# A mixture-of-experts block on one core: twelve weight places in one loop, stacked outputs, and a last expert by column halves

## The chip, the cores and the metric

The kernel runs on one core of one Trainium2 chip. The metric is the device time in microseconds (us) of one execution. The kernel before takes 1091.3 us, the median of 3 runs (1091.21 to 1091.57).

## The reference, cut to what matters

There is one sequence of 256 tokens of width 1024, all in float32. A mixing front (causal pooling, indexed sparse attention, gates, an output projection) makes `x`. The larger part of the work is the mixture of 32 experts behind it:

```python
logits = h @ w_router + b_router
top_vals, top_idx = top_k(logits, 4); gates = softmax(top_vals)
combine = sum(one_hot(top_idx, 32) * gates[..., None])
for e in range(32):
    gu = h @ w1[e] + b1[e]                   # w1[e]: 1024 x 2048
    g_, u_ = min(gu[:, :1024], 7), clip(gu[:, 1024:], -7, 7)
    act = g_ * sigmoid(1.702 * g_) * (u_ + 1)
    out += combine[:, e] * (act @ w2[e] + b2[e])   # w2[e]: 1024 x 1024
return rmsnorm(x + out, final_norm)
```

The weights of one expert are 12 MB, those of all 32 are 384 MB, and each is read once.

## The kernel before

Each expert serves up to 64 slots. TensorE gathers the 64 tokens of an expert with a 0/1 matrix `pick`, multiplies them by `w1` (eight steps of the contraction, L1503), VectorE and ScalarE form the activations (L1020 to L1035, L677), TensorE turns them (L1533) and multiplies by `w2` (four steps, L1552). The result `y` is split into a high part (`ysh`, ScalarE, L692) and a low part (`ysl`, VectorE, L1052), and after each second expert it is scattered back to the tokens, weighted, with three multiplications for each quarter of the output: high by high, high by low, low by high (L1144 to L1146). Every instruction of TensorE stands in one order, written out by hand, and a wait in that order holds everything behind it.

The weights come in chunks of 2 MB, six to an expert: four of `w1`, two of `w2`. The SP queue issues all the loads. A load may go out when the place in SBUF that it fills has been used; TensorE counts used half chunks in the semaphore `chunks_used`, and SP waits for that count. There are 11 places of 2 MB. Experts 0 to 11 are written out one after the other with these places; experts 12 to 27 run in a loop of four experts (L420, L1566) that sees the same memory as four places of 4 MB (`quad`, L418); experts 28 to 31 are written out again with eight places of 2 MB. The last expert (`last_expert`, L1436) has its `w2` loaded by column halves and parts of its loads cut into 1 MB (L430 to L434).

Two smaller loads matter here. `b2s`, the second bias, is loaded among the first expert weights (L410). `gfin`, the gain of the last norm, is loaded into all 128 partitions (512 KB, L412) in the middle of the run, when its place in SBUF is last used, and is read at the very end (L1106).

Of the kernel before, what the change touches and what calls it, by code (L numbers as in the profile page):

```python
# [28 lines left out]
P = 128  # L29
# [10 lines left out]
F = D  # L40
# [26 lines left out]
PLACES = 11  # L67
GROUP = 4
GROUPS = NE // GROUP
PAIRS = NE // 2  # L70
QUADS = 4
TURNS = GROUP * STEPS // 4 // QUADS
FIRST = 3


K_ID, K_TRI, K_ONE, K_IOTA, K_FOLD, K_BAND = 0, 128, 256, 384, 448, 488
# [5 lines left out]
def hybrid_block(nc, x, x_cols, w_idx, w_front, pool_w, pool_scale, rel_bias,  # L82
                 ffn_norm, ffn_cols, w_router, b_router, w12, w2_last, b1, b2, final_norm, consts, bucket_hot, out):
# [6 lines left out]
    with ctx:  # L90
# [19 lines left out]
        hs = new("hs", TB * D).rearrange("p (b d) -> p b d", b=TB)  # L110
        cst = new("cst", K_BAND)
        ident, tri = cst[:, K_ID:K_ID + P], cst[:, K_TRI:K_TRI + P]
        ones, iota1 = cst[:, K_ONE:K_ONE + P], cst[:, K_IOTA:K_IOTA + SLOTS]
        fold = cst[:, K_FOLD:K_FOLD + NE + 1]
        o_gffn = top[0]
        top[0] += D
        gcol = new("gcol", KD)
        ysh = nc.alloc_sbuf_tensor_at("ysh", [P, D], f32r, offset=base + 4 * o_gffn)[:, :].rearrange("p (c n) -> p c n", c=2)
        o_wr = top[0]
        wr = new("wr", KD * NE).rearrange("p (k e) -> p k e", k=KD)  # L120
        br = new("br", NE)
        pscale = new("pscale", 4)
        wiT = new("wiT", SEQ)[DI:DI + NIH, :]
        wi = new("wi", TB * NIH).rearrange("p (b i) -> p b i", b=TB)
# [6 lines left out]
        rs8 = stat[:, 48:50]  # L131


        o1 = top[0]
        r1 = new("r1", 5632)
        o_rt = top[0]
        rt = new("rt", 1536)
        bu = new("bu", HALF, f32r)
        idle = at("idle", top[0] - HALF, HALF)
# [11 lines left out]
        top[0] = o_xs + CHUNK  # L151
# [4 lines left out]
        qT = r1[:, 0:1024].rearrange("p (b t) -> p b t", b=4)  # L156
        kT = r1[:, 1024:2048].rearrange("p (b t) -> p b t", b=4)
        mTh = at("mTh", o1, KD * SEQ, f32r).rearrange("p (k t) -> p k t", k=KD)
        mTl = at("mTl", o1 + 2304, KD * SEQ, f32r).rearrange("p (k t) -> p k t", k=KD)
        xT = r1[:, 2304:4352].rearrange("p (k t) -> p k t", k=KD)  # L160
# [6 lines left out]
        vv = r1[:, 2304:3328].rearrange("p (b c) -> p b c", b=2)  # L167
        logit = r1[:, 3328:4096].rearrange("p (r s) -> p r s", r=2)
        prob = r1[:, 4096:4864].rearrange("p (r s) -> p r s", r=2)
        pT = r1[:, 4864:5632].rearrange("p (r s) -> p r s", r=2)  # L170
        rbc = r1[:, 4864:5120]
        diag = r1[:, 5120:5376].rearrange("p (b t) -> p b t", b=TB)
        hot = r1[0:BUCKETS, 4096:4096 + SEQ]
        table = r1[0:BUCKETS, 4352:4352 + NH]


        parts = r1[:, 0:256]
        b2s = r1[0:2 * NE, 512:1024]
        xgT = [r1[:, o:o + 1024].rearrange("p (k s) -> p k s", k=KD) for o in (1024, 2304)]
        gTh = at("gTh", o1 + 2048, SEQ, f32r)  # L180
        gTl = at("gTl", o1 + 5248, SEQ, f32r)
        gclip = r1[:, 3328:3840]
        act = r1[:, 3840:4352]
        actT = gclip
        bg = at("bg", o1 + 4352, HALF, f32r)
        assert o1 - o_wr >= HALF
        ysl = [at("ysl0", o1, HALF, f32r), at("ysl1", o_wr, HALF, f32r)]
        combT = r1[0:2 * NE, 4864:5120]
        ranker = at("ranker", o1 + 4864, 2 * P, f32r)
        sel = at("sel", o1 + 5504, P, f32r)  # L190
        iota_r = r1[:, 5184:5248]
# [7 lines left out]
        band = rt.rearrange("p (m t) -> p m t", t=P)  # L199
        mixh = at("mixh", o_hs, 1024, f32r).rearrange("p (g t) -> p g t", g=4)  # L200
        mixl = at("mixl", o_hs + 1024, 1024, f32r).rearrange("p (g t) -> p g t", g=4)
        gfin = at("gfin", o_bias, D)
        lg = rt[:, 0:80].rearrange("p (b e) -> p b e", b=2)
        lgt = rt[:, 80:160].rearrange("p (b e) -> p b e", b=2)
        top8 = rt[:, 160:176].rearrange("p (b e) -> p b e", b=2)
        rep8 = rt[:, 176:192].rearrange("p (b e) -> p b e", b=2)
        emask_r = at("emask", o_rt + 192, 2 * NE, f32r).rearrange("p (b e) -> p b e", b=2)
        emask = emask_r.bitcast(f32)
        eexp = rt[:, 256:320].rearrange("p (b e) -> p b e", b=2)
        comb = rt[:, 320:386].rearrange("p (b e) -> p b e", b=2)  # L210
        posn = rt[:, 386:454].rearrange("p (b e) -> p b e", b=2)
        cmax = rt[0:1, 454:455]
        uclip = rt[:, 464:976]
        b1s = rt[:, 464:1488].rearrange("p (i n) -> p i n", i=2)
        pick = rt[:, 976:1232].rearrange("p (b s) -> p b s", b=TB)
        gpick = rt[:, 1232:1488].rearrange("p (b s) -> p b s", b=TB)
        spill = [rt[:, 464:976], rt[:, 976:1488], r1[:, 1024:1536], r1[:, 1536:2048]]
        count = at("count", o_rt + 456, 1, i32, 1)
        gT2 = at("gT2", o_bias + D, SEQ)
        yl = [at(f"yl{c}", o_bias + D + SEQ + c * HALF, HALF) for c in range(2)]  # L220
        junk = at("junk", o_xs, TB * D).rearrange("p (b d) -> p b d", b=TB)
# [27 lines left out]
        quad_loaded = [sem(f"quad_loaded{i}") for i in range(QUADS)]  # L249
# [7 lines left out]
        gfin_loaded = sem("gfin_loaded")  # L257
# [30 lines left out]
        gpick_ready, gT_done, gT_ready = sem("gpick_ready"), sem("gT_done"), sem("gT_ready")  # L288
# [4 lines left out]
        gT_low = sem("gT_low")  # L293
        b1_high, b1_split = sem("b1_high"), sem("b1_split")
        tail_loaded = [sem(f"tail_loaded{i}") for i in range(2)]
        gT2_done, gT2_ready, out_ready = sem("gT2_done"), sem("gT2_ready"), sem("out_ready")
        scaled_ready = sem("scaled_ready")
        half_sig, half_act, half_done, half_ready = sem("half_sig"), sem("half_act"), sem("half_done"), sem("half_ready")
# [5 lines left out]

        END = FIRST * GROUP * CHUNKS
        first = [*o_early, o_hT, o_bias, o_gates, o_att, o_att + CHUNK, o_split, o_split + CHUNK, o_xs]
        assert len(first) == PLACES and o_ring == o_att + SLOT and o_split == o_att + 2 * CHUNK
        place = [at(f"place{i}", off, CHUNK) for i, off in enumerate(first)]
        quad = [at(f"quad{i}", o_quads + 2 * i * CHUNK, 2 * CHUNK) for i in range(QUADS)]


        order = [c % PLACES for c in range(END - 2 * QUADS)] + [0, 1, 2, 3, 6, 7, 8, 9]
        plan = []
        for c, i in enumerate(order):
            uses = [n for n in range(c) if order[n] == i]
            plan.append((i, len(uses) + 1, uses[-1] if uses else None))
        halves = plan[END - 2 * QUADS:]
        slots = [(first[halves[2 * n][0]] - o_quads) // (2 * CHUNK) for n in range(QUADS)]
        assert sorted(slots) == list(range(QUADS))
        for n, (i, _, _) in enumerate(halves):  # L320
            assert first[i] == o_quads + (2 * slots[n // 2] + n % 2) * CHUNK
        gain_free = 2 * (1 + max(c for c, i in enumerate(order) if first[i] == o_bias))
# [17 lines left out]
        def _(sp):  # L340
# [20 lines left out]
            for use in range(3, N_PIECES // 2):  # L361
# [13 lines left out]
                elif use == 17:  # L375
                    sp.dma_start(wr, w_router.rearrange("(k p) e -> p k e", p=P)).then_inc(router_loaded, 16)
                    sp.dma_start(br, b_router.partition_broadcast(P)).then_inc(router_loaded, 16)
                    sp.dma_start(gcol, ffn_cols).then_inc(router_loaded, 16)
                elif use == 18:
                    sp.wait_ge(pool_done, 2)  # L380
                    sp.dma_start(b1s, b1.rearrange("i p n -> p i n")).then_inc(b1_loaded, 16)
# [17 lines left out]
                ((piece_used, N_PIECES),),  # L399
                ((x_ready, 4),),  # L400
            )
            for c in range(5, END):
                if c < PLACES:
                    for signal, n in former_use[c - 5]:
                        sp.wait_ge(signal, n)
                else:
                    sp.wait_ge(chunks_used, 2 * plan[c][2] + 2)
                chunk(c // CHUNKS, c % CHUNKS, place[plan[c][0]], chunk_loaded[plan[c][0]])
                if c == PLACES - 2:
                    sp.dma_start(b2s, b2).then_inc(b2_loaded, 16)  # L410
# [3 lines left out]
            def load_group(r, g):  # L414
                for c in range(TURNS * QUADS):
# [4 lines left out]
            with sp.Fori(FIRST, GROUPS - 1) as g:  # L420
                load_group(0, g)
# [16 lines left out]
            with sp.If(most > SLOTS):  # L438
                with sp.Fori(1, ROUNDS) as r:
                    with sp.Fori(0, GROUPS) as g:  # L440
                        load_group(r, g)
# [1219 lines left out]
```

## Time and profile before

| | before |
|---|---|
| median of 3 runs | 1091.3 us |
| profiled execution | 1090.87 us |
| its span, first to last instruction | 1089.1 us |
| TensorE busy | 93% |
| VectorE, ScalarE busy | 30%, 18% |
| data moved | 437.88 MB |
| granted TensorE clock, mean | 0.996 |

A span is what lies between the first and the last instruction; 1.8 us of the profiled execution lie around it. A busy TensorE counts the modelled time of overlapping matmuls, so 93% does not say that it sets the time. The chain of work that ended last runs 70% over TensorE and 25% over loads; for a kernel whose loads run without a pause that share alone doesn't name the bound, and the reader needs the moved bytes by stretch as well.

### The profile page before, as it was taken

How to read it: one execution, taken by the hardware profiler on the slowest of the kernel's cores; microseconds unless marked ns; L12 is line 12 of the kernel's file. 1: busy time of each engine (PE TensorE's matmuls, PEld its weight loads, DVE VectorE, ACT ScalarE, POOL GpSimd, SP SyncE). 2: the span in 40 equal slices, each digit the busy share in tenths (PEclk: the TensorE clock that was granted, in tenths of full speed). 3: DMA queues.
4: the chain of work that ended last, by engine and by line, in shares of the span. 5: the costliest groups of instructions: out<-in, count | busy, mean ns of one | idle time of the engine just before them, and what ended most of it. 6: DMA issues, size and time to landing. Idle time of an engine off the chain costs nothing.

```text
span 1089.1 us, 12200 instructions
## 1 busy us (share of the span) xinstructions
PE 1014.5 (93%) x4997; PEld 499.4 (46%) x4997; DVE 328.4 (30%) x724; ACT 201.3 (18%) x343; POOL 10.8 (1%) x14
## 2 busy tenths in 40 slices
PE   8999999999999999999989998888989898999897
PEld 7987786434343434343434343434343343434343
DVE  5867575222222222222222222112121211222223
ACT  6456743101110111011101110001010100101012
POOL 0000020000000000000000000000000000000000
PEclk9999999999999999999999999999999999999999
DMA  8686669999999999999999999999999999999994
GB/s 339 272 347 251 257 258 382 397 431 431 430 431 429 431 431 431 430 434 430 437 428 437 428 438 428 438 428 438 428 438 428 438 428 438 428 428 431 430 427 194
DMA packets 29143, 437.88 MB, mean 402 GB/s; under 512 B 4552, under 2 KB 5232, under 8 KB 7088
## 3 DMA queue, kind: packets, MB, share of 16 engines
q1 hardware_dynamic: 28816, 436.80, 94.6%
q8 instruction: 29, 0.48, 0.2%
q10 hardware_dynamic: 288, 0.52, 0.1%
q14 instruction: 10, 0.08, 0.0%
HBM read 436.26 MB, written 2.11 MB: 403 GB/s over the span
## 4 chain that ended last, share of the span: by engine, by line
PE 70%; DMA 25%; DVE 2%; issue 1%; ACT 1%; SPq 0%; ACTq 0%; DVEq 0%
PE bank L1503 28%; DMA quad<-in_w 22%; PE bank L1552 14%; PE bank L1144 6%; PE bank L1145 5%; PE bank L1146 5%; PE bank L1390 3%; DMA place<-in_w 3%; PE bank L1446 1%; PE bank L1346 1%; PE bank L1533 1%; PE bank L1467 1%; DMA ring<-in_w_idx 1%; PE bank L1512 0%; PE bank L1474 0%
## 5 line engine op out<-in xcount | busy, mean ns | idle before, releaser
L1503 PE MATMUL bank<-quad,r 128*64 128x512 f32 x1024 | 228.0, 598 | 29.4 <-DMA quad<-in_w 29.4
L1503 PE MATMUL bank<-place,r 128*64 128x512 f32 x960 | 210.7, 594 | 4.4 <-DMA place<-in_w 4.4
L1503 PEld LDWEIGHTS bank<-quad,r 128*64 128x64 f32 x1024 | 75.7, 138 | 172.0 <-issue 155.3
L1021 DVE TENSOR_SCALAR r<-bank 128x512 f32<-128x512 f32 x32 | 22.1, 692 | 398.1 <-PE bank L1503 385.8
L1503 PEld LDWEIGHTS bank<-place,r 128*64 128x64 f32 x960 | 67.2, 137 | 137.5 <-issue 129.7
L1552 PE MATMUL bank<-quad,r 128*64 128x512 f32 x512 | 113.4, 595 | 8.6 <-issue 6.0
L1052 DVE TENSOR_TENSOR ysl<-bank,ysh 64x512 fp32r<-64x512 f32 x62 | 42.7, 689 | 254.9 <-ACT ysh L692 254.0
L1552 PE MATMUL bank<-place,r 128*64 128x512 f32 x480 | 106.3, 594 | 7.7 <-issue 7.0
L677 ACT ACTIVATE r<-r 128x512 f32<-128x512 f32 x31 | 19.6, 632 | 453.3 <-DVE r L1021 453.3
L692 ACT ACTIVATE ysh<-bank 64x512 fp32r<-64x512 f32 x62 | 36.7, 592 | 225.4 <-PE bank L1552 224.7
L744 DVE TENSOR_TENSOR wl<-ring,wh 128x1024 fp32r<-128x1024 f32 (+1 forms) x52 | 63.9, 1241 | 36.6 <-ACT wh L520 36.1
L1552 PEld LDWEIGHTS bank<-quad,r 128*64 128x64 f32 x512 | 40.9, 137 | 72.0 <-issue 72.0
L1552 PEld LDWEIGHTS bank<-place,r 128*64 128x64 f32 x480 | 39.7, 137 | 65.8 <-issue 65.0
L1390 PEld LDWEIGHTS bank<-rt,hs 128*128 128x128 f32 x528 | 61.5, 192 | 13.7 <-issue 12.9
L1390 PE MATMUL bank<-rt,hs 128*128 128x128 f32 x528 | 66.1, 278 | 0.0
L520 ACT ACTIVATE wh<-ring 128x1024 fp32r<-128x1024 f32 (+1 forms) x52 | 53.7, 1041 | 56.3 <-PE bank L1146 54.8
L1144 PE MATMUL bank<-wh,hTh 128*128 128x512 f32 x96 | 39.0, 406 | 0.0
L1145 PE MATMUL bank<-wl,hTh 128*128 128x512 f32 x96 | 37.6, 392 | 0.0
L1146 PE MATMUL bank<-wh,hTl 128*128 128x512 f32 x96 | 37.4, 390 | 0.0
L1533 PE MATMUL bank<-cst,r 128*128 128x128 f32 x124 | 19.4, 279 | 12.1 <-DVE r L1035 12.1
L686 ACT ACTIVATE r<-bank 128x512 f32<-128x512 f32 x31 | 18.5, 597 | 61.6 <-PE bank L1533 61.6
L1058 DVE TENSOR_TENSOR r<-bank,gcol 128x512 f32<-128x512 f32 x32 | 22.1, 691 | 23.2 <-PE bank L1390 22.6
(221 smaller groups left out, 859.8 us busy)
## 6 DMA issues: line engine op xcount, KB each, us to landing
quad<-in_w SPq DMA_DIRECT2D x48, 4096.0 KB, 30.0
place<-in_w SPq DMA_DIRECT2D x93, 2048.0 KB, 22.7
ring<-in_w_front SPq DMA_DIRECT2D x24, 1024.0 KB, 5.3
place<-in_w SPq DMA_DIRECT2D x2, 1024.0 KB, 33.6
place<-in_w_last SPq DMA_DIRECT2D x1, 2048.0 KB, 35.1
place<-in_w_last SPq DMA_DIRECT2D x2, 1024.0 KB, 33.8
ring<-in_w_idx SPq DMA_DIRECT2D x2, 768.0 KB, 6.9
xs<-in_x SPq DMA_DIRECT2D x2, 512.0 KB, 10.2
```

The costliest lines, as they stand in the source:

```text
L520: nc.scalar.activation(piece_cols(wh[n % LOOK], n), ring_piece(n), ACT.Copy).then_inc(high_ready, 1)
L692: nc.scalar.activation(ysh[own, c, :], YT[c * SLOTS:(c + 1) * SLOTS, :], ACT.Copy)\
L744: nc.vector.tensor_tensor(piece_cols(wl[n % LOOK], n), ring_piece(n), piece_cols(wh[n % LOOK], n).bitcast(f32), ALU.subtract)\
L1021: nc.vector.tensor_scalar(gclip, GA[:, :], LIMIT, None, ALU.min).then_inc(gclip_ready, 1)
L1052: nc.vector.tensor_tensor(ysl[c][own, :], YT[c * SLOTS:(c + 1) * SLOTS, :], ysh[own, c, :].bitcast(f32), ALU.subtract).then_inc(y_low, 1)
L1144: mm(o, ah, bh, start=start and first_in_bank, stop=False, skip_group_check=True)
L1145: mm(o, ah, bl, start=False, stop=False, skip_group_check=True)
L1146: return mm(o, al, bh, start=False, stop=stop, skip_group_check=True)
L1390: ins = mm(bk[:, k * P:(k + 1) * P], hs[:, b, d], pick[:, b, :], start=b == 0, stop=b == TB - 1)
L1503: ins = mm(bk[part, :], xgT[i // 2 % 2][:, k, own], w[:, c1:c1 + HALF], start=False, stop=k == KD - 1)
L1533: ins = nc.tensor.transpose(GA[:, c * P:(c + 1) * P], act[:, c * P:(c + 1) * P], ident)
L1552: ins = mm(YT[part, :], a_k, w[:, kk, c1:c1 + HALF], start=k == 0, stop=k == KD - 1)
```

## The change

- **Places and loop.** There are 12 places of 2 MB, one pair of experts. After the first pair, pairs 1 to 14 run in one loop of two experts with 2 MB loads, and the 4 MB view is gone. The gathered tokens `xgT` and other work buffers share memory so that the twelfth place fits.
- **Slot weights in the activations.** `combine` is brought to the slots by small matmuls (`slot_gates`) and multiplied into the activations, so the scatter matrix is a plain 0/1 matrix `gT`. `b2` is added once, near the end (`second_bias`), instead of in the first four experts.
- **Stacked outputs.** High and low part of `y` stand in the upper and lower 64 rows of one matrix, and `gT` stands there twice, so that one multiplication for each quarter replaces three.
- **Last expert by column halves.** `w1` of expert 31 comes in column halves (`w1_last`), so that half of the activations is formed while the second half is multiplied. Its `w2` comes first by rows 0 to 511, then by column halves of rows 512 to 1023, the last in two pieces of 512 KB.
- **Small loads.** `b2s` is loaded in the front. The 512 KB load of `gfin` is replaced by one row, `gfin_row` (1x1152, 4.5 KB), which `final_factors` spreads over the partitions with two matmuls. It is issued behind the loads of the last pair, and TensorE does `final_factors` between expert 30 and expert 31.

The diff, cut to its core (SP first, then TensorE, then ScalarE and VectorE):

```diff
-PLACES = 11
+PLACES = 12
...
-            for c in range(5, END):
...
-            sp.wait_ge(chunks_used, gain_free)
-            sp.dma_start(gfin, final_norm.partition_broadcast(P)).then_inc(gfin_loaded, 16)
...
-                    sp.dma_start(quad[i], w12[g * GROUP + c // 3, c % 3, :, :]).then_inc(quad_loaded[i], 16)
...
+            for c in range(5, PLACES):
+                for signal, n in former_use[c - 5]:
+                    sp.wait_ge(signal, n)
+                chunk(c // CHUNKS, c % CHUNKS, place[c], chunk_loaded[c])
+            def place_free(up, c):
+                sp.wait_ge(chunks_used, up * (2 * STEPS) + 2 * (c - PLACES + 1))
+            def load_pair(r, p):
+                for c in range(PLACES):
+                    place_free(r * PAIRS + p, c)
+                    chunk(2 * p + c // CHUNKS, c % CHUNKS, place[c], chunk_loaded[c])
+            with sp.Fori(1, PAIRS - 1) as p:
+                load_pair(0, p)
+            for c in range(PLACES):
+                i = c - CHUNKS
+                place_free(PAIRS - 1, c)
+                if i < 0:
+                    chunk(NE - 2, c, place[c], chunk_loaded[c])
...
+                else:
+                    sp.dma_start(place[c][:, 0:SLOT], w2_last[0, :, :]).then_inc(chunk_loaded[c], 16)
+                    for h in range(2):
+                        o = SLOT + h * PIECE
+                        sp.dma_start(place[c][:, o:o + PIECE], w2_last[1, :, h * PIECE:(h + 1) * PIECE])\
+                            .then_inc(tail_loaded[2 + h], 16)
+            sp.wait_ge(chunks_used, (PAIRS - 1) * (2 * STEPS) + 4)
+            sp.dma_start(gfin_row, final_row).then_inc(gfin_loaded, 16)
...
+            def scatter(u, i):
+                pe.wait_ge(y_low, 2 * u + 2)
+                for b in range(TB):
+                    for c in range(2):
+                        mm(YSUM[2 * b + c][:, :], gT[:, i, b * P:(b + 1) * P], y[:, c, :], start=False, stop=True,
+                           skip_group_check=True).then_inc(scattered, 1)
...
+            def final_factors():
+                pe.wait_ge(gfin_loaded, 16)
+                for c, bk in enumerate((GATHER, UA)):
+                    mm(bk[:, :], gfin_row[:, D:D + P], gfin_row[:, c * HALF:(c + 1) * HALF],
+                       start=True, stop=True).then_inc(gfin_done, 1)
...
+                first_matrix(range(4))
+                pe.wait_ge(gfin_ready, 2)
+                last_bias(UA, hi)
+                scatter(u - 1, 0)
+                first_matrix(range(4, 6))
+                activations_turned(0)
+                first_matrix(range(6, 8))
+                for j in (KD, KD + 1):
...
+                        ins = second_matrix(c, 2 * (j - KD), w[:, 0, part], w[:, 1, part])
+                    ins.then_inc(chunks_used, 1)
+                activations_turned(1)
+                pe.wait_ge(chunk_loaded[PLACES - 1], 16 * PAIRS)
+                pe.wait_ge(lastT_ready, 2)
+                for c in range(2):
...
+                        ins = second_matrix(c, k, w[:, k - 4, :], w[:, k - 3, :])
...
+                for c in range(2):
+                    pe.wait_ge(last_low, 2 * c + 1)
...
+                if final:
+                    second_bias()
+                    final_factors()
+                    pe.wait_ge(sel_ready, u + 2)
+                    last_bias(GA, lo)
+                    return
...
+                    if final:
+                        for c, bk in enumerate((GATHER, UA)):
+                            a.wait_ge(gfin_done, c + 1)
+                            nc.scalar.activation(gfin[:, c * HALF:(c + 1) * HALF], bk[:, :], ACT.Copy).then_inc(gfin_ready, 1)
...
-            v.wait_ge(gfin_loaded, 16)
+            v.wait_ge(gfin_ready, 2)
```

How the order of the instructions moves is seen at two places.

The SP queue before, from the last 2 MB loads of experts 0 to 11 into the loop with 4 MB loads; `gfin` stands between them (in these rows `place_105` to `place_115` are places 0 to 10, `quad_116` to `quad_119` the four 4 MB places):

```order
L349 DMA place_113<-in_w 128x4096 [waits chunks_used]
L349 DMA place_114<-in_w 128x4096 [waits chunks_used]
L412 DMA gfin<-in_final_norm 128x1024 [waits chunks_used]
L420 UNCONDITIONAL_BRANCH
L420 ISA
L418 ISA [waits chunks_used]
L418 DMA quad_116<-in_w 128x8192
```

The SP queue of the change, at the end of the loads (`place_109` to `place_120` are places 0 to 11):

```order
L413 DMA place_115<-in_w_last 128x4096 [waits chunks_used]
L413 DMA place_116<-in_w_last 128x4096 [waits chunks_used]
L413 DMA place_117<-in_w_last 128x4096 [waits chunks_used]
L416 DMA place_118<-in_w_last 128x2048 [waits chunks_used]
L417 DMA place_118<-in_w_last 128x2048
L416 DMA place_119<-in_w 128x2048 [waits chunks_used]
L417 DMA place_119<-in_w 128x2048
L419 DMA place_120<-in_w_last 128x2048 [waits chunks_used]
L422 DMA place_120<-in_w_last 128x1024 x2
L425 DMA gfin_row<-in_final_row 1x1152 [waits chunks_used]
```

The load of the last norm's gain moved from the middle of the loads to the end of the queue, and became one row.

TensorE before, from the second matrix of expert 30 to the first matrix of expert 31 (`r_59` holds activations and gathered tokens):

```order
L1552 MATMUL bank<-place_106,r_59 64x512 [waits chunk_loaded1]
L1552 MATMUL bank<-place_106,r_59 64x512 x7
L1346 MATMUL bank<-bg,sel 128x512
L1446 MATMUL bank<-place_107,r_59 64x512 [waits chunk_loaded2]
L1446 MATMUL bank<-place_107,r_59 64x512 x7
```

TensorE of the change at the same place (`place_115` is place 6, with the first chunk of expert 31):

```order
L1619 MATMUL bank<-place_114,gclip 64x512 x7
L1481 MATMUL bank<-b2s,combT 128x256 [waits combT_ready,b2_loaded]
L1481 MATMUL bank<-b2s,combT 128x256 x3
L1481 MATMUL bank<-b2s,combT 128x256 [waits b2_added]
L1481 MATMUL bank<-b2s,combT 128x256
L1481 MATMUL bank<-b2s,combT 128x256 [waits b2_added]
L1481 MATMUL bank<-b2s,combT 128x256
L1488 MATMUL bank<-gfin_row 128x512 [waits gfin_loaded]
L1488 MATMUL bank<-gfin_row 128x512
L1494 MATMUL bank<-bg,sel 64x512 [waits sel_ready]
L1494 MATMUL bank<-bu,sel 64x512
L1511 MATMUL bank<-place_115,xgT 64x512 [waits chunk_loaded6]
```

Between the two experts TensorE now adds the second bias and waits for `gfin_loaded` before the first matrix of expert 31.

## Rows read from the trace of the kernel before

**Rows 1.** The page: data rate in 40 slices of the span (GB/s), and the SP queue.

```profile
GB/s 339 272 347 251 257 258 382 397 431 431 430 431 429 431 431 431 430 434 430 437 428 437 428 438 428 438 428 438 428 438 428 438 428 438 428 428 431 430 427 194
...
q1 hardware_dynamic: 28816, 436.80, 94.6%
```

**Rows 2.** Busy times by stretch; last three columns: granted clock, DMA share, GB/s.

```profile
185.00:220.00 35.00, 34.50 (x172) 14.43 (x170) 7.93 (x19) 4.83 (x8) 0.00 (x0) 1.00 0.95 384
...
500.00:950.00 450.00, 406.00 (x1951) 172.98 (x1949) 95.22 (x209) 45.59 (x74) 0.00 (x0) 1.00 1.00 433
...
1065.00:1070.00 5.00, 5.00 (x22) 2.57 (x18) 2.75 (x6) 0.72 (x2) 0.00 (x0) 1.00 0.97 411
1070.00:1075.00 5.00, 4.65 (x25) 2.09 (x26) 0.54 (x3) 2.24 (x5) 0.00 (x0) 1.00 0.34 144
```

**Rows 3.** The chain of waits in order of time: start, us, what.

```profile
292.15 13.88 PE bank L1503 x64
...
505.23 13.88 PE bank L1503 x64
...
569.57 8.56 PE bank L1503 x32
...
656.31 29.99 DMA quad<-in_w
...
830.70 29.81 DMA quad<-in_w
...
1039.88 0.23 PE bank L1146
...
1045.73 7.09 PE bank L1552 x32
1053.26 13.88 PE bank L1446 x64
...
1071.05 7.09 PE bank L1467 x32
1078.14 3.65 PE bank L1474 x8
```

**Rows 4.** DMA issues by line and stretch: KB each, us to landing.

```profile
place<-in_w SPq DMA_DIRECT2D x1, 2048.0 KB, 9.4
...
gcol<-in_ffn_cols SPq DMA_DIRECT2D x1, 4.0 KB, 6.7
...
quad<-in_w SPq DMA_DIRECT2D x48, 4096.0 KB, 30.0
...
gfin<-in_final_norm SPq DMA_DIRECT2D x1, 512.0 KB, 24.9
...
place<-in_w_last SPq DMA_DIRECT2D x2, 1024.0 KB, 33.8
```

**Rows 5.** Timeline of the SP queue: when loads were issued.

```profile
83.13 0.43 SPq L349 DMA_DIRECT2D place<-in_w  x1
...
87.08 2.42 SPq L378 DMA_DIRECT2D gcol<-in_ffn_cols  x1
...
1039.62 0.43 SPq L434 DMA_DIRECT2D place<-in_w_last  x1
```

**Rows 6.** Timeline of the tail on TensorE, VectorE and ScalarE.

```profile
1067.19 0.69 DVE L1021 TENSOR_SCALAR r<-bank 128x512 f32<-128x512 f32 x1 [12.30 <-PE bank L1446]
...
1069.23 0.76 DVE L1031 TENSOR_TENSOR r<-rt,r 128x256 f32<-128x256 f32 x2
...
1070.05 0.66 PE L1453 MATMUL bank<-cst,r 128*128 128x128 f32 x4
...
1071.99 1.28 ACT L512 ACT_TABLE_LOAD   x1 [0.72 <-issue]
```

**Rows 7.** Busy times in 2 us steps around one wait of TensorE (columns as in rows 2).

```profile
568.00:570.00 2.00, 0.43 (x2) 0.33 (x4) 0.00 (x0) 0.00 (x0) 0.00 (x0) 0.79 1.06 459
570.00:572.00 2.00, 2.00 (x6) 0.54 (x4) 0.00 (x0) 0.00 (x0) 0.00 (x0) 0.50 0.99 426
```

More of the change, by code:

```diff
@@ L308, in hybrid_block @@
+        assert len(first) == PLACES == 2 * CHUNKS and o_ring == o_att + SLOT and o_split == o_att + 2 * CHUNK
         place = [at(f"place{i}", off, CHUNK) for i, off in enumerate(first)]
[L309 to L322, printed above, removed]
+        combT = at("combT", first[0], SEQ)
+        gfin_row = at("gfin_row", first[1], D + P)[0:1, :]
@@ L324, in hybrid_block @@
+        gfin = at("gfin", first[2], D)
+        lgclip, lact, lsig = (at(n, first[3] + i * HALF, HALF) for i, n in enumerate(("lgclip", "lact", "lsig")))
+        lyh = [at(f"lyh{c}", first[4] + c * HALF, HALF, f32r) for c in range(2)]
+        lyl = [at(f"lyl{c}", first[4] + D + c * HALF, HALF, f32r) for c in range(2)]
+        junk = at("junk", first[5], TB * D).rearrange("p (b d) -> p b d", b=TB)
         block = ctx.enter_context(nc.Block())
@@ L399, in _ @@
                 ((piece_used, N_PIECES),),
+                ((piece_used, N_PIECES),),
                 ((x_ready, 4),),
             )
-            for c in range(5, END):
-                if c < PLACES:
-                    for signal, n in former_use[c - 5]:
-                        sp.wait_ge(signal, n)
-                else:
[L407 to L410, printed above, removed]
@@ new lines, in first_picks, with make_picks, scale_xgT @@
+                ins.then_inc(picked_first, 1)
+            def make_picks(e):
+                nc.vector.tensor_copy(cpick, comb[:, :, bass.ds(e, 2)])
+                for b in range(TB):
+                    for i in range(2):
+                        ins = nc.vector.tensor_scalar(pick[:, b, i * SLOTS:(i + 1) * SLOTS], iota,
+                                                      posn[:, b, bass.ds(e + i, 1)], None, ALU.is_equal)
+                ins.then_inc(pick_ready, 1)
+            def scale_xgT(halves, h):
+                v.wait_ge(gather_done, halves)
+                nc.vector.tensor_tensor(xgT[:, 4 * h:4 * h + 4, :], GATHER[:, :].rearrange("p (k s) -> p k s", k=4),
+                                        gcol[:, 4 * h:4 * h + 4].unsqueeze(2).to_broadcast([P, 4, P]), ALU.mult)\
+                    .then_inc(xgT_ready, 1)
@@ L1050, in expert_group @@
+                    if i == 0:
+                        v.wait_ge(gT_done, up + 1)
+                        for half in (slice(0, SLOTS), slice(SLOTS, P)):
+                            nc.vector.tensor_copy(gT[half, 1, :], GATHER[0:SLOTS, SEQ:2 * SEQ]).then_inc(gT_twice, 1)
+                    make_sel(e + 1)
+                    if i == 0 and not final:
+                        make_picks(e + 2)
+                    if i:
+                        scale_xgT(r * HALVES + 2 * p + 3, 0)
                     for c in range(2):
@@ new lines, in slots_to_tokens, with biases, second_bias @@
+            def slots_to_tokens():
+                for b in range(TB):
+                    ins = nc.tensor.transpose(YT[lo, b * P:(b + 1) * P], own_pick(b, 0), ident)
+                ins.then_inc(gT_done, 1)
+            def biases(n):
+                pe.wait_ge(sel_ready, n)
+                bias1(GA, bg)
+                bias1(UA, bu)
+            def second_bias():
+                pe.wait_ge(b2_loaded, 16)
+                pe.wait_ge(combT_ready, 1)
+                for n, q in enumerate((0, 2, 1, 3)):
+                    rows, c = slice(q * NE, (q + 1) * NE), (q % 2) * SEQ
+                    if n >= 2:
+                        pe.wait_ge(b2_added, 2 * n - 2)
+                    for b in range(TB):
+                        mm(YSUM[2 * b + q // 2][:, c:c + SEQ], combT[rows, b * P:(b + 1) * P], b2s[rows, :],
+                           start=False, stop=True, skip_group_check=True).then_inc(b2_added, 1)
@@ L1450, in last_expert @@
-                for h, bk in enumerate((GA, GATHER)):
-                    pe.wait_ge(half_act, h + 1)
+                if i == 0:
+                    slot_gates(r * PICKS + p)
+                if former:
+                    scatter(u - 1, 1 - i)
+                if i == 0:
+                    slots_to_tokens()
+                elif not final:
+                    pe.wait_ge(gT_twice, 2 * up + 2)
+                    pe.wait_ge(pick_ready, r * PICKS + p + 2)
+                    gather(0)
+                pe.wait_ge(act_ready, u + 1)
```

679 lines of the change are left out of this document (320 added, 359 removed).

## The prediction

> **What bounds the kernel now.** I read the data rate by slices first. From about 185 us to the end the weights stream at 430 to 433 GB/s with hardly a gap [rows 1, 2]; the experts cannot end before the last weights have landed. TensorE looks as busy, so I read the chain of waits next. While the places filled ahead last, a pair of experts takes TensorE (505.23 - 292.15) / 4 = 53.3 us [rows 3]; once they are used up it waits for loads, and a pair takes (830.70 - 656.31) / 3 = 58.1 us [rows 3]. So TensorE is 5 us per pair faster than the stream, and three things set the time: gaps in the stream, its rate, and what is left when it ends. An average load engine ends at 1070 + 0.34 x 5 = 1071.7 us [rows 2]; the last 1 MB load lands 33.8 us after its issue at 1039.6, at 1073.4 us [rows 4, 5]. TensorE then still multiplies until 1078.1, scatters until 1081.8, and the span ends at 1089.1 [rows 3].
>
> **The stream.** *Twelfth place.* From 185 to 220 us the rate is 384 GB/s, for the next load waits for a used place: 35 x (1 - 384/431) = 3.8 us are missing. One more 2 MB load is 2.1 MB / 431 GB/s = 4.9 us of cover, enough to fill them. I take -3.8 (0 if TensorE opens later by as much; at most -4.9). *Small loads.* The 512 KB of `gfin` leave the stream, -1.2, and the 128 KB of `b2s` move to a stretch where the stream has gaps, -0.3. *Load size.* The 48 loads of 4 MB [rows 4], 201.3 MB, ran at 433 GB/s [rows 2], the slices with 2 MB loads at 430 to 431 [rows 1]: at 430.5, 467.6 instead of 464.9 us, +2.7 (0 to +4.3, the latter at 429). Sum -2.6: an average engine ends at 1069.1, the last load lands at 1070.8.
>
> **TensorE per pair.** Scattering takes 8 instead of 12 multiplications of 0.23 us [rows 3], -0.9. The slot gates add 8 tiny multiplications and `xgT` has one buffer now; I estimate +1 to +2 and a pair of 53 to 55 us. That costs nothing while it is under 58.
>
> **The row behind the weights.** This is the step that decides. `gfin_row` is issued when TensorE has used the first four steps of expert 30, behind all loads of the last pair. In a stream that is never idle, ten 2 MB loads, 10 x 4.9 = 49 us, are in the queue ahead of it then. `final_factors` waits for it, and TensorE's order is fixed: the whole of expert 31 stands behind that wait. Does a small transfer pass large ones? All these loads are in one queue [rows 1]. `gcol`, 4 KB, was issued at 87.1 behind a 2 MB load of 83.1; that load landed after 9.4 us, at 92.5, and `gcol` after 6.7 us, at 93.8 [rows 4, 5]. `gfin`, 512 KB or 1.2 us of stream, took 24.9 us [rows 4]. So small loads queue. Expert 30's last chunk lands six loads before the end, at 1070.8 - 29.2 = 1041.6; with 3.5 us for that chunk and some 2 for the second bias TensorE stands at the wait from 1047. The row comes when the stream ends: between the first engines to end, just before 1070 [rows 2] less 2.6, or 1067.4, and the last, 1070.8. It needs few of the engines, so I take the average end, 1069.1: a wait of 22 us.
>
> The Trainium skill, "DMA: Bandwidth & Descriptors", "Queues, rings and completion order" and the section on why a DMA adds 16, has each engine consume its ring of a queue in order, and a one-row transfer use a single engine, the lowest-numbered. By that the row lands when that one engine is through, anywhere from 1067.4 to 1070.8; if it had to wait for all engines, as the two loads above read, at 1070.8, and the sum below would be 1.7 us higher. No row here shows a transfer of one row.
>
> **What is left behind the wait**, all on TensorE, without waits for weights:
> - `final_factors`: two full-width float32 products, 4 of the 8 records that took 3.65 us [rows 3]: 1.8.
> - `last_bias` twice, 4 records each of the kind of which 64 take 13.88: 2 x 0.87 = 1.7.
> - first matrix of expert 31, 64 such records: 13.9.
> - the scatter of expert 30, 4 x 0.23: 0.9.
> - turning the activations: about 0.5 for the first half, whose values are ready by then, and for the second 1.0, as from 1070.05 to 1071.05 before [rows 3, 6]. Forming that second half takes 2.8 us (1067.19 to 1069.99 before [rows 6]) beside 3.5 us of `w2` steps: nothing.
> - second matrix: 7.1.
>
> Sum 26.9 (26 to 28). *Clock.* After 22 us of waiting TensorE restarts. The nearest rows are of a short wait (TensorE busy for 0.43 of 2 us): the granted clock fell to 0.50, the 1.2 GHz level, and the next 32 records took 8.56 instead of 7.1 [rows 3, 7]. I take +1.5 (0 to +5, most of the first 7 us at half speed; a gain is excluded, waiting never raised the clock).
>
> *The end.* From the end of the second matrix to the end of the span it was 1089.1 - 1078.1 = 11.0 [rows 3]. The scatter becomes shorter, but its second half waits for a copy and a subtraction of `y`; and ScalarE now reads `count` between that copy and the squares, which took 0.72 us of issue beside other work before [rows 6]. I take 11.5 (10.5 to 13).
>
> **Sum.** 1069.1 + 26.9 + 1.5 + 11.5 = 1109.0 us of span, and 1.8 around it: 1110.8, against 1090.9 of the profiled execution, +19.9. The median of the runs is 0.4 above that execution, so I predict 1111.
>
> **Rivals.** *The row passes the weights (10%).* If a single small row were served ahead of the queue, `final_factors` would find its data, and the column halves would do their work: the last 512 KB land at 1070.8, some 1.5 us of multiplications follow, then 11.5 and 1.8: 1085.6, faster by 5. It decides if `gfin_row` lands before 1047. For it: no transfer of one row is in the trace, and a transfer on one engine does not wait for the other fifteen. Against it: that engine's own share of ten loads is still ahead.
>
> *The loop slows TensorE (3%).* With 2 MB loads TensorE waits twice as often; if its clock fell at each wait, the pair might need 60 us. The third pair begins at 292 [rows 3], expert 30 thirteen pairs later, and half a pair, 27, lies between there and the wait: it matters only over (1069 - 27 - 292) / 13 = 57.7 us a pair; at 60 the wait for the row is gone and everything ends 13 x 2.3 = 30 us later, 1141. Against it: from 500 to 950 us, waiting at every load, the mean clock reads 1.00 [rows 2], and the fall that I looked at was short enough to leave that mean [rows 7].
>
> *The forecast (87%)* holds wherever TensorE arrives at the wait before the row does.
>
> **Numbers.** Two measurements of this kernel can be told apart by about 0.2%, 2.2 us. The forecast and the slow loop are slower, 90%. The passing row is faster, except if the stream gains nothing from the twelfth place: 9% faster, 1% the same. The range follows the likeliest case: the low end, 1067.4 + 26 + 0 + 10.5 + 1.8 = 1105.7, taken at 1105; the high end, with not all bounds at once, 1117. It leaves out the other cases and a little of this one.
>
> **What would show it.** Right: `gfin_row`, 4.5 KB, with about 49 us from issue to landing; a wait of some 22 us of TensorE at `final_factors`, the longest of all; no wait for weights in expert 31; the rate from 185 to 220 us over 425 GB/s; 430 GB/s in the loop; the last weights landing near 1071; the granted clock at 0.50 where TensorE restarts. Wrong: a landing of `gfin_row` within a few us; then the last products follow the last weights by 2 us and the time lies near 1086. A loop that keeps TensorE busy for over 57 us a pair would refute the price of TensorE.

## The result, and the profile after

The changed kernel takes 1119.69 us (median; 1119.23 to 1120.11) against 1091.30: a ratio of 1.0257, 95% interval 1.0245 to 1.0269. It is slower, as forecast, but by 28.4 us and not by 20: the forecast was 1111 with a range of 1105 to 1117. The profiled execution took 1120.1 us with a span of 1118.3, 1.8 around it as before.

First the page of the kernel after: rate by slices, granted clock by slices (answers to [rows 1]).

```profile
PEclk9999999899999999999999999999999999999868
...
GB/s 329 266 340 252 299 248 423 403 428 429 428 426 430 431 426 428 431 426 428 431 428 427 430 430 427 428 431 427 428 430 430 427 429 430 426 428 430 424 185 39
```

The stream is again without gaps, but now it ends well ahead of the end (185 GB/s in the last slice but one, 39 in the last), and the clock dips there. The busy times by stretch (columns as in [rows 2]: last three are granted clock, DMA share, GB/s) give its rate, 428 to 429 where [rows 2] read 433 from 500 to 950 us, and the clock around the restart.

```profile
185.00:220.00 35.00, 32.87 (x158) 12.68 (x156) 8.95 (x24) 3.74 (x8) 0.00 (x0) 0.90 0.98 407
220.00:300.00 80.00, 77.98 (x404) 32.78 (x402) 17.67 (x36) 10.65 (x19) 0.00 (x0) 1.00 1.01 428
...
500.00:950.00 450.00, 407.03 (x2064) 161.10 (x2062) 91.43 (x201) 54.13 (x101) 0.00 (x0) 1.00 1.01 429
...
1060.00:1070.00 10.00, 0.00 (x0) 0.00 (x0) 0.00 (x0) 0.00 (x0) 0.00 (x0) 0.50 1.01 420
...
1074.00:1076.00 2.00, 1.06 (x2) 0.54 (x3) 0.00 (x0) 0.00 (x0) 0.00 (x0) 0.50 0.38 150
...
1080.00:1082.00 2.00, 2.00 (x6) 0.53 (x6) 0.00 (x0) 0.00 (x0) 0.00 (x0) 0.50 0.00 0
...
1084.00:1086.00 2.00, 2.00 (x12) 0.62 (x10) 0.00 (x0) 0.00 (x0) 0.00 (x0) 1.00 0.00 0
```

The chain of waits holds the deciding step. Start, us, what (as in [rows 3]; line 1488 is `final_factors`, 1494 `last_bias`, 1511 the first and 1528 the second matrix of expert 31):

```profile
267.79 13.91 PE bank L1583 x64
...
320.66 13.91 PE bank L1583 x64
...
1051.92 22.97 DMA gfin_row<-in_final_row
1074.94 3.78 PE bank L1488 x4
1078.72 1.90 PE bank L1494 x4
1080.62 8.49 PE bank L1511 x32
...
1103.19 3.68 PE bank L1528 x24
1106.89 0.39 ACT lyh L698
```

The timeline of SyncE's queue and of TensorE shows the same wait from both sides (start, us, engine, line, operation; in brackets the idle time before it and what ended it).

```profile
1036.23 4.63 SPq L419 DMA_DIRECT2D place<-in_w_last  x1
1040.90 10.98 SPq L422 DMA_DIRECT2D place<-in_w_last  x2
1051.92 1.10 SPq L425 DMA_DIRECT2D gfin_row<-in_final_row  x1
...
1074.94 3.78 PE L1488 MATMUL bank<-gfin_row 1*128 1x512 f32 x4 [20.28 <-DMA gfin_row<-in_final_row]
```

TensorE stands idle for 20.28 us; then 31.9 us of its work follow (1074.94 to 1106.87) and 11.4 us of the end. Against the forecast of the span, 1109.0, the row came 5.8 us later than 1069.1, TensorE took 31.9 instead of 26.9 + 1.5 = 28.4, and the end 11.4 instead of 11.5: 5.8 + 3.5 - 0.1 = 9.2 us, which is the whole miss (1118.3 - 1109.0 = 9.3) but for rounding. So there are three things to test: that the queue, and nothing about the row, makes the wait; why the stream is slow; what the clock costs.

### The profile page after: what moved, and what is told of

It is laid out like the page before. It is cut to its first block, busy times and chain, and to the rows that moved or that the text cites. A ratio compares the mean times of both kernels' runs of the same rounds, so it can differ in the third digit from the quotient of the medians.

```text
span 1118.3 us, 13315 instructions
## 1 busy us (share of the span) xinstructions
PE 1019.6 (91%) x5251; PEld 481.6 (43%) x5251; DVE 324.5 (29%) x712; ACT 220.1 (20%) x399; POOL 10.8 (1%) x14
## 4 chain that ended last, share of the span: by engine, by line
PE 56%; DMA 20%; SPq 15%; DVE 5%; issue 2%; ACT 1%; another core or an unknown queue 0%; DVEq 0%; ACTq 0%
PE bank L1583 22%; DMA place<-in_w 18%; SPq L335 15%; PE bank L1619 12%; PE bank L1172 4%; PE bank L1173 4%; PE bank L1174 4%; PE bank L1420 2%; DMA gfin_row<-in_final_row 2%; PE bank L1511 1%; DVE act L1041 1%; DVE act L1031 1%; PE bank L1374 1%; DVE act L1033 1%; PE bank L1600 1%
## 5 line engine op out<-in xcount | busy, mean ns | idle before, releaser
L1583 PE MATMUL bank<-place,xgT 128*64 128x512 f32 x1984 | 441.2, 596 | 36.2 <-DMA place<-in_w 36.2
L1583 PEld LDWEIGHTS bank<-place,xgT 128*64 128x64 f32 x1984 | 137.8, 137 | 323.2 <-issue 262.7
L1619 PE MATMUL bank<-place,gclip 128*64 128x512 f32 x992 | 222.2, 601 | 7.5 <-ACT gclip L674 7.4
L1619 PEld LDWEIGHTS bank<-place,gclip 128*64 128x64 f32 x992 | 69.3, 138 | 140.6 <-issue 126.3
L1054 DVE TENSOR_TENSOR y<-bank,y 64x512 fp32r<-64x512 f32 x62 | 42.7, 689 | 227.5 <-ACT y L680 226.5
L680 ACT ACTIVATE y<-bank 64x512 fp32r<-64x512 f32 x62 | 36.7, 592 | 217.1 <-PE bank L1619 216.4
L1420 PEld LDWEIGHTS bank<-pick,hs 128*128 128x128 f32 x512 | 60.7, 191 | 15.1 <-issue 13.0
L1420 PE MATMUL bank<-pick,hs 128*128 128x128 f32 x512 | 64.1, 278 | 0.0
L1446 PE MATMUL bank<-y,gT 128*128 128x512 f32 x124 | 36.8, 418 | 0.0
L1172 PE MATMUL bank<-hTh,wh 128*128 128x256 f32 x88 | 25.3, 287 | 2.1 <-DVE wl L748 2.1
## 6 DMA issues: line engine op xcount, KB each, us to landing
place<-in_w SPq DMA_DIRECT2D x186, 2048.0 KB, 47.9
```

The costliest lines, as they stand in the source:

```text
L680: nc.scalar.activation(y[0:SLOTS, c, :], YT[c * SLOTS:(c + 1) * SLOTS, :], ACT.Copy).then_inc(y_high, 1)
L1054: nc.vector.tensor_tensor(y[SLOTS:P, c, :], YT[c * SLOTS:(c + 1) * SLOTS, :], y[0:SLOTS, c, :].bitcast(f32), ALU.subtract).then_inc(y_low, 1)
L1172: mm(o, ah, bh, start=start and first_in_bank, stop=False, skip_group_check=True)
L1420: ins = mm(bk[:, k * P:(k + 1) * P], hs[:, b, d], pick[:, b, :], start=b == 0, stop=b == TB - 1)
L1446: mm(YSUM[2 * b + c][:, :], gT[:, i, b * P:(b + 1) * P], y[:, c, :], start=False, stop=True, skip_group_check=True).then_inc(scattered, 1)
L1583: ins = mm(bk[part, :], xgT[:, k, own], w[:, c1:c1 + HALF], start=False, stop=k == KD - 1)
```

## The experiments

**1. The row on another queue.** One transfer moves from SyncE to ScalarE.

```diff
-            sp.wait_ge(chunks_used, (PAIRS - 1) * (2 * STEPS) + 4)
-            sp.dma_start(gfin_row, final_row).then_inc(gfin_loaded, 16)
 (ScalarE, after its sigmoid of expert 30)
+                    if final:
+                        a.wait_ge(chunks_used, (PAIRS - 1) * (2 * STEPS) + 4)
+                        nc.scalar.dma_start(gfin_row, final_row).then_inc(gfin_loaded, 16)
```

> The changed kernel with one thing moved: the 4.6 KB row of gains is issued by ScalarE on its own queue, after its sigmoid of expert 30, instead of by SyncE behind the last loads. Theory (the row waited for the weights queued ahead of it on the same queue): it lands within 3 us of its issue, before 1045 us; the 23 us wait of TensorE at final_factors is gone; the last weights still land near 1076.5, some 1.7 us of multiplications and the 11.4 us end follow, span 1089 to 1091, time 1088 to 1094. Rival A (the row is slow because all 16 load engines are busy, whatever the queue): it lands after 1065 again, time 1115 to 1120. Rival B (the queue passes the row, but TensorE loses the 20 us elsewhere, by waits for the weights of expert 31 or a slower end): the row lands early and the time stays over 1100.

Measured (`e_rowq`): 1095.85 us (ratio to before 1.0034, interval 1.0022 to 1.0047), 23.8 less than the changed kernel. The view of the row's own tile in this run (line numbers from here on are a few higher): the issue, and TensorE's use of it.

```profile
L1489 PE MATMUL bank<-gfin_row x4: 587/587/692, 1054.1 to 1055.5; 1*128 1x512 f32 x4
L667 ACTq DMA_DIRECT2D gfin_row<-in_final_row x1: 527/527/527, 1042.2 to 1042.2; - x1
```

The DMA queues from 1045.0 to 1046.8 us (packets, MB, share of the 16 load engines) show the row's landing. q10 is ScalarE's queue, and these two packets are its only ones from 1038 to 1056 us.

```profile
q1 hardware_dynamic: 47, 0.75, 98.3%
q10 hardware_dynamic: 2, 0.00, 0.6%
```

Issued at 1042.2, the row was through by 1046.8, some 4.6 us later and not the 3 expected, and it was there when TensorE came at 1054.1, with 428 GB/s of weights running on; rival A falls, and so does B. The Trainium skill, "DMA: Bandwidth & Descriptors", "Queues, rings and completion order", has an engine serve one queue's ring in order and take turns between queues: both runs agree, 23 us behind the weights on their queue, some 4.6 on another. The time is 1.9 us above the expected range. The busy times by stretch of this run show what is left: the wait is gone, yet the granted clock still falls.

```profile
1055.00:1056.00 1.00, 1.00 (x6) 0.18 (x1) 0.00 (x0) 0.60 (x1) 0.00 (x0) 1.00 1.00 426
1056.00:1058.00 2.00, 2.00 (x7) 0.49 (x8) 0.00 (x0) 0.60 (x1) 0.00 (x0) 0.64 0.96 406
1058.00:1060.00 2.00, 2.00 (x6) 0.47 (x4) 0.00 (x0) 0.00 (x0) 0.00 (x0) 0.51 1.00 418
1060.00:1062.00 2.00, 2.00 (x12) 0.70 (x10) 0.00 (x0) 0.00 (x0) 0.00 (x0) 1.00 0.99 414
```

TensorE is busy all through these stretches; ahead of the fall it ran the second bias (operands of 32 rows) and the products of the one-row operand.

**2. What the clock costs.** Idle products ahead of the wait keep TensorE busy.

```diff
             def final_factors():
+                for _ in range(48):
+                    mm(GATHER[:, 0:K_TRI], ident, cst[:, 0:K_TRI], start=True, stop=True)
                 pe.wait_ge(gfin_loaded, 16)
```

The first try drew its count from a constant that the products at the kernel's start use too:

> The changed kernel with 48 idle products of 232 float32 columns (about 19 us) into a free bank ahead of the wait in final_factors; nothing reads them. Theory (the clock that fell in the wait cost more than the 1.5 us that I took): the granted clock stays at 1.00 (2.4 GHz) through the wait, final_factors takes 1.8 to 2.0 instead of 3.78 us, last_bias 0.9 instead of 1.90, the next 32 records 7.0 instead of 8.49, and the time falls by 3.5 to 5 us to 1114.7 to 1116.2. Rival (those three were slow for another reason, their float32 operands from one partition or the banks they write): the clock reads 1.00 but the three durations stay, time 1118 to 1121.

Measured (`e_warm`): 1152.28 us; the longer start shifted everything by 34 us, and the time says nothing. Again with a count of its own:

> The idle products once more, 48 of 232 float32 columns ahead of the wait in final_factors, with a count of their own this time: the count in the run before was shared with the idle products at the very start of the kernel and drew those out by some 34 us as well. From the end of that run's trace: granted clock 1.00 until the row lands, final_factors 2.0 instead of 3.8 us, last_bias 1.0 instead of 1.9, but the next 32 records 8.7 us again, for the clock falls behind those two. So the time falls by 2.5 to 3 us, to 1116.5 to 1117.5. Rival (the shift of 34 us made that picture): the 32 records take 7.0, time 1114.5 to 1116.

Measured (`e_warm2`): 1116.24 us (1113.62 to 1118.30), 3.4 less than the changed kernel. This median lies between two groups, and so says little by itself: 1113.6 and 1114.3 with a mean granted clock of 0.997 to 0.998, 1118.2 and 1118.3 with 0.992 to 0.993. The profiled one is of the latter. Its timeline of TensorE:

```profile
1053.47 19.07 PE L1487 MATMUL bank<-cst 128*128 128x232 f32 x96
1073.93 2.21 PE L1490 MATMUL bank<-gfin_row 1*128 1x512 f32 x4 [1.39 <-DMA gfin_row<-in_final_row]
...
1077.98 9.25 PE L1513 MATMUL bank<-place,xgT 128*64 128x512 f32 x32
```

And its busy times by stretch:

```profile
1054.00:1073.00 19.00, 18.54 (x95) 17.64 (x93) 0.00 (x0) 0.00 (x0) 0.00 (x0) 1.00 1.00 415
...
1074.00:1076.00 2.00, 2.00 (x4) 0.59 (x4) 0.00 (x0) 0.60 (x1) 0.00 (x0) 0.89 0.12 49
1076.00:1078.00 2.00, 2.00 (x7) 0.31 (x6) 0.00 (x0) 0.60 (x1) 0.00 (x0) 0.50 0.00 0
```

The clock held at 2.4 GHz through the wait and `final_factors` took 2.21 instead of 3.78; then it fell all the same in this execution, and the 32 records behind took 9.25. In the two executions whose mean clock reads 0.997 to 0.998, which have no profile, 1119.7 - 1114 = 5.7 us are gone. Not all of it need be the clock: the row landed at 1073.93 in the profile of this run and at 1074.94 in that of the changed kernel. By the three durations alone the clock costs 3.78 + 1.90 + 8.49 = 14.2 us for what I priced at 9.7 us at full clock, so 4.5. I take 4.5 to 5.7 us. A part is the wait's; the other part is a fall that comes without any wait as well (first experiment). That the products with few rows bring it on is not shown: the profile of `e_rowq_align`, below, has the same products and reads 1.00 from 1050 to 1062 us. What makes the fall come in one execution and not in another stays open.

**3. Why the stream runs at 428.** Of the ways in which the two kernels differ I took the chip and the place of the weights in device memory first.

> The kernel before, unchanged, with a profile of its own beside the others. Theory P (the 2 MB loads run at 428 GB/s in the changed kernel because of what the changed kernel is: its inputs or its loop): the stretch from 220 to 300 us reads 430 to 431 GB/s again, and e_rowq on the same chip 428. Rival (a difference of the chip or of the execution): b_again reads 428 to 429 here, or e_rowq 430 to 431. Time 1091 in both.

Measured (`b_again`): 1092.61 us (one execution). Then the kernel before with the two inputs added to its list and never read:

> The kernel before, with the two further inputs of the changed kernel (4 MB and 4.6 KB) declared in the same places and never read, so that what lies behind them in device memory moves. Theory (the place of the weights in device memory sets the rate of the 2 MB loads): 428 GB/s from 220 to 300 us, time 1093 to 1096. Rival (the rate goes with the kernel's own order of loads and places): 430 to 431, time 1091.

Measured (`b_inputs`): 1090.96 us, ratio 0.9997 (0.9987 to 1.0007), and 430 GB/s from 220 to 300 us. Neither the chip nor the inputs do it: the first experiment, on the same chip, read 428 GB/s from 220 to 300 us, and `b_again`, by its busy times:

```profile
220.00:300.00 80.00, 78.50 (x376) 32.59 (x374) 19.27 (x44) 8.90 (x14) 0.00 (x0) 1.00 1.01 430
...
500.00:950.00 450.00, 403.09 (x1943) 172.55 (x1941) 95.24 (x209) 45.59 (x74) 0.00 (x0) 1.00 1.00 433
```

Left was the kernel's own layout. Worked out from the allocations, the places before start at byte 48640 of a partition, 95 x 512; the change's new small tables put them at 32608, which is 96 past a multiple of 256. Two runs move them, by 32 bytes each:

```diff
+        top[0] = -(-top[0] // 16) * 16      (the changed kernel: to 32640, 128 past)
         o_quads = top[0]
```

> The changed kernel with its twelve places moved up by 32 bytes in each partition, so that they start at a multiple of 64 bytes, as those of the kernel before do; the change's new tables before them had left them 32 bytes past one. Theory (the start address of the places sets the rate of the 2 MB loads): 430 to 431 GB/s from 220 to 300 and from 500 to 950 us instead of 428; the stream ends and the row lands some 4 us earlier, near 1071; time 1115 to 1116.5. Rival (twelve places, their order, or the loop of SyncE): 428 again, time 1119 to 1120.5.

Measured (`e_align`): 1119.47 us, and by its busy times still 428 GB/s: by itself a miss.

```profile
220.00:300.00 80.00, 77.98 (x404) 32.65 (x402) 17.67 (x36) 10.66 (x19) 0.00 (x0) 1.00 1.01 428
```

But the same move of the kernel before, off its boundary:

```diff
+        top[0] += 8                         (the kernel before: to 48672, 32 past)
         o_quads = top[0]
```

> The kernel before with its places moved by 32 bytes off the multiple of 64, nothing else. Theory of the start address: 428 GB/s in the stretches with 2 MB loads, some 431 with 4 MB loads, 4 to 5 us more over the whole stream, time 1094 to 1097. Rival: 430 to 431 and 433, time 1090.5 to 1092.

Measured (`b_shift`): 1097.52 us, ratio 1.0059 (1.0044 to 1.0075), 0.5 above the expected range, from one line that computes nothing. Its busy times by stretch:

```profile
220.00:300.00 80.00, 78.49 (x378) 32.55 (x376) 19.26 (x44) 8.89 (x14) 0.00 (x0) 1.00 1.01 427
...
500.00:950.00 450.00, 404.70 (x1931) 172.82 (x1929) 95.19 (x209) 45.54 (x74) 0.00 (x0) 0.99 1.00 431
```

So the address changes the rate, and by `e_align` a multiple of 128 is too little. Moved by 256 instead of 32 bytes:

> The kernel before with its places moved by 256 bytes, so that they start at a multiple of 256 but not of 512 bytes. If a multiple of 512 is needed: 426 to 429 GB/s from 220 to 300 us and a time of 1094 to 1098, like the move by 32 bytes (1097.5). If 256 is enough: 430 and 1091 to 1092.5.

Measured (`b_shift256`): 1091.87 us (one execution), and in its busy times the old rates:

```profile
220.00:300.00 80.00, 78.49 (x376) 32.59 (x374) 19.26 (x44) 8.90 (x14) 0.00 (x0) 1.00 1.01 431
...
500.00:950.00 450.00, 406.03 (x1943) 173.26 (x1941) 95.20 (x209) 45.59 (x74) 0.00 (x0) 0.99 1.00 433
```

And the changed kernel on a boundary, at 32256 = 63 x 512 (the room comes from small tables; two more, `posn` and `comb`, are packed into one):

```diff
-        gate = new("gate", 2)
-        cpick = new("cpick", 2 * TB)...
+        small = new("small", 8)             (gate, cpick and count in one)
...
-        eexp = new("eexp", TB * NE)...
+        eexp = at("eexp", o_s + 1024, TB * NE)...
```

> The changed kernel with its places at a multiple of 512 bytes, as they stand in the kernel before (three small tables packed together and one laid over a free stretch make the room); computation and order unchanged. The run at a multiple of 128 bytes still read 428, the one of the kernel before moved by 32 bytes fell from 430 to 427. Theory (the places' start address decides, and the 512 bytes are what the kernel before had): 430 to 431 GB/s from 220 to 950 us, the row lands near 1071, time 1114.5 to 1116. Rival (in the changed kernel the twelve places or the loop set 428 whatever the address): 428, time 1119 to 1120.5.

Measured (`e_512`): 1113.47 us (1112.54 to 1114.46), 6.2 less than the changed kernel and 1 below the range. Its busy times by stretch:

```profile
220.00:300.00 80.00, 77.99 (x404) 32.70 (x402) 17.67 (x36) 10.66 (x19) 0.00 (x0) 1.00 1.01 430
...
500.00:950.00 450.00, 410.88 (x2090) 164.09 (x2086) 94.04 (x205) 54.78 (x102) 0.00 (x0) 1.00 1.01 431
```

And its chain of waits, at the row and at the end of the second matrix:

```profile
1045.81 22.13 DMA gfin_row<-in_final_row
...
1067.98 3.78 PE bank L1491 x4
...
1100.25 0.40 ACT lyh L701
```

The row lands at 1067.9 instead of 1074.9. At 431 instead of some 428.5 GB/s the stretch from 220 to 1070 us takes 5 us less, an estimate from these rates; the rest of the 6.2 may lie in the start, where the rate from 185 to 220 us varies between executions (405 to 419 GB/s in the profiles of the runs with twelve places off the boundary). With the two runs of the kernel before this settles it: where the places start, counted from a multiple of 256 bytes, sets the rate of the loads. A start that is a multiple of 256 and not of 512 was tried in the kernel before alone, in one execution.

The Trainium skill, "DMA: Bandwidth & Descriptors", "How a descriptor splits into AXI transactions", has a transfer cut into transactions that start at multiples of 256 bytes, with one more where it starts off one. It tells this of what a transfer reads; here the start of what it writes was moved. The runs agree on the 256. For 16 KB pieces that rule gives 65 transactions for 64, an estimate of 1.6%; the stretches with 2 MB loads show 0.9% (431 to 427) at 32 bytes past and 0.7% (431 to 428) at 96 and 128 past, so the measured price is smaller.

**4. The repairs together.** The row on ScalarE's queue, first with the places at a multiple of 128:

> The row on ScalarE's queue and the places at a multiple of 64 bytes together. If the two add up: the weights and TensorE's arrival at expert 31 come 4 us earlier than in the run with the row alone, time 1091 to 1093, about that of the kernel before. Rival (TensorE's own work, not the stream, sets when it arrives at expert 31): the same as with the row alone, 1095 to 1096.5.

Measured (`e_rowq_align`): 1094.55 us, ratio 1.0028 (1.0019 to 1.0037): 1.3 less than the run with the row alone, between the two ranges. Its stretch from 220 to 300 us reads 428 GB/s again: the 128 bytes gained the stream nothing, so nothing was there to add, and the rival was not tested. The executions again part by the granted clock: five at 0.997 to 0.998 took 1092.2 to 1093.2, six at 0.995 took 1094.6 to 1096.3.

Then at a multiple of 512:

> The row on ScalarE's queue and the places at a multiple of 512 bytes. If both gains add: weights and TensorE's arrival at expert 31 some 4 us earlier than with the row alone (1095.85), time 1089 to 1092, within 0.2% of the kernel before. Rival (TensorE's own work sets the tail): 1094 to 1096.

Measured (`e_rowq_512`): 1089.07 us (1088.17 to 1092.54), ratio 0.9983 (0.9975 to 0.9992). The two gains add: the address is worth 6.2 us by itself and 6.8 beside the row's 23.8. With both the change is faster than the kernel before, by 0.17%, a small difference whose interval stays below 1. TensorE now has work without a break behind expert 30, so the last run takes work out of there:

```diff
                 for k in range(KD):      (first matrix of expert 30)
+                    if final and k == 5:
+                        (the turned combT)
+                    if final and k == 6:
+                        second_bias()
+                    if final and k == 7:
+                        final_factors()
...
-                if final:                (behind its second matrix)
-                    second_bias()
-                    final_factors()
```

> As the run before it, and the second bias and the final factors (some 4.4 us of TensorE) moved from behind the second matrix of expert 30 into its first matrix, where TensorE waits for loads; the row is laid into the first place and issued by ScalarE after two steps of expert 30. Theory (with the row out of the way TensorE's queue behind expert 30 is the bound, 28 us of work against 29 us of loads): 3 to 5 us less than with row and address alone, and no fall of the granted clock behind expert 30: 1085 to 1088. Rival (the row comes too late, or the two blocks delay the second half of expert 30 as much as they free): 1089 to 1093.

Measured (`e_early_512`): 1087.87 us (1087.59 to 1089.32), ratio 0.9976 (0.9965 to 0.9987): faster than both kernels, by 0.24% against the kernel before, and inside the expected 1085 to 1088. But the gain over the run before it is 1.2 us, in medians of executions that overlap, and not the 3 to 5 expected. Its chain:

```profile
1029.90 1.11 PE bank L1483 x8
...
1034.09 1.91 PE bank L1492 x4
...
1041.83 7.09 PE bank L1628 x32
1048.92 1.01 PE bank L1498 x4
1049.92 7.02 PE bank L1515 x32
...
1071.03 3.68 PE bank L1532 x24
```

The clock holds (32 records in 7.02), but the second matrix of expert 30 starts at 1041.83, and in the profile of the run before it at 1039.77, although the load for the second half of its first matrix landed 1.4 us earlier here (1025.4 against 1026.8). So the two blocks gave back 2.1 + 1.4 = 3.5 of the 4.4 us that they freed, which leaves about what was gained. The rest of the chain still runs through TensorE, to 1074.7.

## Why the prediction was right and wrong

**The row behind the weights** was right in its mechanism, and it is most of the slowdown: the row came as the stream ran out, and with the row elsewhere 23.8 of the 28.4 us go; what then stays over the kernel before is less than the address costs. The wait of 20.3 us, forecast as 22, agrees in part by chance: TensorE came to it at 1054.7 instead of 1047 and the row at 1074.9 instead of 1069.1. The 49 us from issue to landing were wrong, 23 in the trace: SyncE itself took 4.6 us over the issue of one late load and 11.0 over the next two, between which the program has no wait, and came to the row late ([rows 5] read 0.43 for one). It changed nothing, for the row's turn came with the weights. The row is one packet on its queue, beside one for the count (experiment 1), so one engine carried it, and it landed at 1074.9 while the stream was still running out at 150 GB/s. It did not wait for all engines.

**The stream** was the step that failed. Its sum was -2.6 us; the row came at 1074.9 instead of 1069.1. The term for the load size, +2.7 at 430.5 GB/s, let only the 4 MB loads slow down, and for that change it was about right on a boundary: from 500 to 950 us `e_512` reads 431 with 2 MB loads, [rows 2] 433 with 4 MB, 2.1 us. What was missing was a term for the places' address, which the diff moves without a word, by the sizes of the tables ahead of them: 6.2 us by `e_512`. With it the whole stream fell to some 428.5 GB/s. From 430.5 and 433 [rows 1, 2] that is 450 x 4 / 429 = 4.2 us from 500 to 950 us and some 400 x 2 / 428 = 1.9 in the other stretches from 220 us on, an estimate of 6.1 instead of 2.7. My upper bound of 4.3 at 429 GB/s was for another reason and too narrow. **The twelfth place** gave about half: the stretch from 185 to 220 us rose from 384 [rows 2] to 407, not to over 425: 35 x 23 / 428 = 1.9 us instead of 3.8. These two, 3.4 + 1.9 = 5.3, are nearly all of the 5.8 us by which the row came late.

**The clock** was the second miss: +1.5 (0 to +5) against 3.78 + 1.90 + 8.49 = 14.2 us for records that I priced at 1.8 + 0.9 + 7.0, so 4.5, inside the bounds, and at most 5.7 by the runs of the second experiment. That is 3.0 of the 3.5 us that TensorE took over the forecast. I took the price from a short wait [rows 7], behind which only the 32 records were slow; here `final_factors` and `last_bias` ran at 1.2 GHz as well.

**TensorE per pair**: 320.66 - 267.79 = 52.9 us, forecast 53 to 55, and no cost. **The end**: 11.4 for 11.5. **The rivals**: the row did not pass the weights on their own queue; the loop did not slow TensorE. The small loads that left the stream were not tested by themselves.

With the address repaired, `e_512` at 1113.5 lies inside the range, but by luck: there the row came 1.2 us early, and TensorE's part was 32.3 us (1067.98 to 1100.25) instead of 28.4.

## What to carry to other kernels

A small transfer on which an engine waits does not belong at the end of the queue of a stream that never pauses: here 4.5 KB arrived when the stream ran out, and some 4.6 us after its issue on another engine's queue. Look at where the destination of a stream starts whenever a change adds or removes tables ahead of it, and keep it at a multiple of 256 bytes. And price the records behind a long wait, the small ones first, at half clock until a trace shows otherwise.

## What the runs showed of the hardware

- The start of a 2 MB load's destination in its partition matters: 430 to 431 GB/s at a multiple of 256 or 512 bytes, 427 to 428 at 32, 96 and 128 past a multiple of 256; over the whole run some 6.2 us in the changed kernel and 6.5 in the kernel before.
- The granted clock fell to 0.51 within a stretch in which TensorE was busy without a break (1056 to 1060 us of the first experiment), behind products of 32 and of one row. The same products in `e_rowq_align` read 1.00. What decides it is not shown.
- With twelve places SyncE's issues of loads became long, all through the loop and not only at its end: a median of 2.9 us for the 186 loads of line 335, where the 93 of line 349 before took 0.33 (ns, least/median/most):

```profile
L349 SPq DMA_DIRECT2D place<-in_w x93: 327/328/584, 56.4 to 1025.1; - x93
...
L335 SPq DMA_DIRECT2D place<-in_w x186: 328/2908/7052, 56.5 to 997.1; - x186
```

  A load of these lines lands a median of 22.7 us after its issue before and 47.9 after, which is time for some 5 and 10 loads of 4.9 us, an estimate. Why the issue takes longer is not shown. The stream has no gap for it (DMA share 1.01), but it made the row's issue late.
